# Eight raw weight slots in the expert stage, with gate and up rows dealt to partitions in pairs

### Which function is being tuned?

```python
grp_idx = argmax(x @ w_grp + b_grp)              # 4 groups
top_val, top_idx = top_k(in_group_logits, 2)     # 8 experts in a group
hg = einsum('td,edf->tef', x, w_gate)            # w_gate, w_up: (32, 2048, 256)
hu = einsum('td,edf->tef', x, w_up)
hid = silu(hg) * hu * combine[..., None]
y = einsum('tef,efd->td', hid, w_down)           # w_down: (32, 256, 2048)
```

### What does the change do?

Within the expert stage a unit's raw slot is its number modulo 8; the slots of `w_hi` and `w_lo` stay four. The four additional raw slots lie in the first 4096 columns of `work`, which held the normalised rows `xn` until they were split into `m_hi` and `m_lo`; the load of the first unit in slot 4 therefore waits for that split. A load in the stage waits for the unit eight before it.

A gate or up load took rows p and 128+p of its 256 to partition p, as two runs of 1 KB. It now takes rows 2p and 2p+1, one run of 2 KB. The columns of `m_hi` and `m_lo` are permuted in the same way when they are written, so that the products add up the same terms, and the product reads gate and up of a row half as two runs of 256 columns.

```diff
+DEEP = 8
+        more_raw = wk(0, RING * UNIT_K * W).rearrange("p (s r n) -> p s r n", s=RING, r=UNIT_K)
+        def raw_at(slot):
+            return raw[:, slot] if slot < RING else more_raw[:, slot - RING]
-        def load_unit(sp, fl, j, sources):
-            slot = (fl.u + j) % RING
-            sp.wait_ge(low_ready, fl.unit(j) + 1)
+        def load_unit(sp, fl, j, sources, behind=RING):
+            slot = fl.raw_slot(j)
+            sp.wait_ge(low_ready, fl.unit(j) + 1 + RING - behind)
...
-            act.wait_ge(raw_ready[slot], fl.turn(j))
+            act.wait_ge(raw_ready[rslot], fl.turn(j))
             act.wait_ge(unit_used, fl.unit(j) + 1)
-            act.activation(w_hi[:, slot], raw[:, slot], ACT.Copy).then_inc(high_ready, 1)
+            act.activation(w_hi[:, slot], raw_at(rslot), ACT.Copy).then_inc(high_ready, 1)
...
+        def by_half(w, slot, r):
+            return w[:, slot].rearrange("p a (r f) -> p a r f", r=UNIT_K)[:, :, r, :]
...
+        def by_unit(a):
+            return a.rearrange("p t (u r c) -> p (t u) r c", r=UNIT_K, c=P)
+        xn_by_unit = xn.rearrange("p t (u c r) -> p (t u) r c", r=UNIT_K, c=P)
-            act.activation(m_hi, xn, ACT.Copy).then_inc(m_split_hi, 1)
+            act.activation(by_unit(m_hi), xn_by_unit, ACT.Copy).then_inc(m_split_hi, 1)
-            pool.tensor_tensor(m_lo, xn, m_hi, ALU.subtract).then_inc(m_split_lo, 1)
+            pool.tensor_tensor(by_unit(m_lo), xn_by_unit, by_unit(m_hi), ALU.subtract).then_inc(m_split_lo, 1)
...
                     for j in range(UNITS):
+                        if j == RING:
+                            sp.wait_ge(m_split_lo, 1)
                         load_unit(sp, fl, j, [
-                            (m[bass.ds(row + j * UNIT_K * P, UNIT_K * P), :].rearrange("(r p) f -> p r f", p=P), None, a)
-                            for m, a in ((gates, 0), (ups, D_EXPERT))])
+                            m[bass.ds(row + j * UNIT_K * P, UNIT_K * P), :].rearrange("(p r) f -> p (r f)", p=P)
+                            for m in (gates, ups)], behind=DEEP)
...
-                    load_chunk(sp, fl, downs, g * (PER_GROUP * D_EXPERT), cp * (2 * W) + s * W)
+                    load_chunk(sp, fl, downs, g * (PER_GROUP * D_EXPERT), cp * (2 * W) + s * W, behind=DEEP)
```

More of the change, by code:

```diff
@@ L112, in __init__, with unit, slot, raw_slot @@
         self.u, self.c, self.terms = 0, 0, []
[L114 to L117, removed]
-        return v
+        self.ring, self.since, self.full = RING, 0, 0
+    def unit(self, j=0):
+        v = self.u + j
+        for reg, units, _, _ in self.terms:
+            v = reg * units + v
+        return v
+    def slot(self, j):
+        return (self.u + j) % RING
+    def raw_slot(self, j):
+        return (self.u + j) % self.ring
     def turn(self, j):
-        v = 32 * ((self.u + j) // RING) + 32
-        for reg, units, _ in self.terms:
-            v = reg * (units // RING * 32) + v
-        return v
+        before = self.full if self.raw_slot(j) < RING else 0
+        v = 32 * (before + (self.u + j - self.since) // self.ring) + 32
+        for reg, units, _, ring in self.terms:
+            v = reg * (units // ring * 32) + v
+        return v
+    def turns_of(self, ring):
+        assert self.u % DEEP == 0
+        self.full += (self.u - self.since) // self.ring
+        self.ring, self.since = ring, self.u
     def chunk(self):
         v = self.c
-        for reg, _, chunks in self.terms:
+        for reg, _, chunks, _ in self.terms:
             v = reg * chunks + v
@@ L138, in loop @@
     def loop(self, eng, trips, units, chunks):
-        assert units % RING == 0 and chunks % 2 == 0
+        assert units % self.ring == 0 and chunks % 2 == 0
         u, c = self.u, self.c
         with eng.Fori(0, trips) as i:
-            self.terms.append((i, units, chunks))
+            self.terms.append((i, units, chunks, self.ring))
             yield i
@@ L149, in optional @@
     def optional(self, eng, flag, units, chunks):
+        assert units % self.ring == 0
         u, c = self.u, self.c
@@ L154, in optional @@
         self.u, self.c = u, c
-        self.terms.append((flag, units, chunks))
+        self.terms.append((flag, units, chunks, self.ring))
 def program(nc, d, tab_at, out):
@@ L213, in program @@
         sub_gain = rows[:, 436:692]
-        raw_ready = [sem(f"raw_ready{i}") for i in range(RING)]
+        raw_ready = [sem(f"raw_ready{i}") for i in range(DEEP)]
         low_ready = sem("low_ready")
@@ L226, in program @@
         vecs_ready = sem("vecs_ready")
-        def load_unit(sp, fl, j, sources):
-            slot = (fl.u + j) % RING
+        more_raw = wk(0, RING * UNIT_K * W).rearrange("p (s r n) -> p s r n", s=RING, r=UNIT_K)
[4 more added lines that the diff above has]
+            sp.wait_ge(low_ready, fl.unit(j) + 1 + RING - behind)
+            for r, src in enumerate(sources):
+                sp.dma_start(raw_at(slot)[:, r, 0:src.shape[-1]], src).then_inc(raw_ready[slot], 16)
@@ L231, in load_unit, with load_halves @@
+        def load_halves(sp, fl, j, mats):
+            slot = fl.raw_slot(j)
             sp.wait_ge(low_ready, fl.unit(j) + 1)
[L232 to L236, removed]
+            for a, m in enumerate(mats):
+                sp.dma_start(raw_at(slot)[:, :, a * D_EXPERT:(a + 1) * D_EXPERT],
+                             m.rearrange("(r p) f -> p r f", p=P)).then_inc(raw_ready[slot], 16)
@@ L238, in load_chunk @@
+        def load_chunk(sp, fl, wt, row, c0, units=UNITS, n=W, behind=RING):
             for j in range(units):
-                load_unit(sp, fl, j, [(wt[bass.ds(row + (UNIT_K * j + r) * P, P), bass.ds(c0, n)], 0, n)
-                                      for r in range(UNIT_K)])
+                load_unit(sp, fl, j, [wt[bass.ds(row + (UNIT_K * j + r) * P, P), bass.ds(c0, n)]
+                                      for r in range(UNIT_K)], behind)
             fl.next(units)
         def high(act, fl, j):
-            slot = (fl.u + j) % RING
@@ L245, in high @@
-            act.wait_ge(raw_ready[slot], fl.turn(j))
+            slot, rslot = fl.slot(j), fl.raw_slot(j)
+            act.wait_ge(raw_ready[rslot], fl.turn(j))
             act.wait_ge(unit_used, fl.unit(j) + 1)
-            act.activation(w_hi[:, slot], raw[:, slot], ACT.Copy).then_inc(high_ready, 1)
+            act.activation(w_hi[:, slot], raw_at(rslot), ACT.Copy).then_inc(high_ready, 1)
         def low(dve, fl, j):
-            slot = (fl.u + j) % RING
+            slot = fl.slot(j)
             dve.wait_ge(high_ready, fl.unit(j) + 1)
-            dve.tensor_tensor(w_lo[:, slot], raw[:, slot], w_hi[:, slot], ALU.subtract).then_inc(low_ready, 1)
+            dve.tensor_tensor(w_lo[:, slot], raw_at(fl.raw_slot(j)), w_hi[:, slot], ALU.subtract).then_inc(low_ready, 1)
@@ L269, in chunk_ps, with product @@
             return out_ps[(fl.c - 1 - chunks_after) % 2]
-        def product(pe, fl, acts, units=UNITS, n=W, tiles=NT, by_channel=False, hooks=None):
+        def product(pe, fl, acts, units=UNITS, n=W, tiles=NT, by_channel=False, hooks=None, halves=False):
             ps = out_ps[fl.c % 2]
@@ L291, in product @@
                             o = ps[:, t, 0:n]
-                            pairs = [(acts[0](k, t), w_hi[:, slot, r, 0:n]), (acts[0](k, t), w_lo[:, slot, r, 0:n]),
-                                     (acts[1](k, t), w_hi[:, slot, r, 0:n])]
+                            hi, lo = ((by_half(w, slot, r) if halves else w[:, slot, r, 0:n]) for w in (w_hi, w_lo))
+                            pairs = [(acts[0](k, t), hi), (acts[0](k, t), lo), (acts[1](k, t), hi)]
                             first = k == 0
@@ L913, in moe_pe @@
             pe.wait_ge(g_hi, i * 4 + 4)
-            product(pe, fl, gathered, tiles=1, hooks={1: turn_select})
+            product(pe, fl, gathered, tiles=1, halves=True, hooks={1: turn_select})
             with fl.loop(pe, PER_GROUP // 2 - 1, 2 * UNITS, 2) as ep:
                 for s in range(2):
-                    product(pe, fl, gathered, tiles=1, hooks={3: lambda: turn_hidden(ep * 2 + s, s)})
-            product(pe, fl, gathered, tiles=1, hooks={3: lambda: turn_hidden(PER_GROUP - 2, 0)})
+                    product(pe, fl, gathered, tiles=1, halves=True, hooks={3: lambda: turn_hidden(ep * 2 + s, s)})
+            product(pe, fl, gathered, tiles=1, halves=True, hooks={3: lambda: turn_hidden(PER_GROUP - 2, 0)})
             pe.wait_ge(hid_lo, i * 8 + PER_GROUP)
@@ L1210, in sp_rg @@
                     row = g * (2 * 256) + hh * 256
-                    load_unit(sp, fl, 0, [
-                        (m[bass.ds(row, 256), :].rearrange("(r p) f -> p r f", p=P), None, a)
-                        for m, a in ((ga, 0), (gx, 256))])
+                    load_halves(sp, fl, 0, [m[bass.ds(row, 256), :] for m in (ga, gx)])
                     fl.next(1)
@@ L1858, in _ @@
             sum_sp(sp, fl, d["w_out"][0], 0)
+            sp.wait_ge(low_ready, fl.unit() + RING)
```

(4 more changed lines are left out.)

### Where does the old version spend its time?

How to read it: one execution, slowest core, us unless ns; L and a number is a source line. 1 busy time by engine, 2 the same in 40 slices (tenths; PEclk the granted TensorE clock), 3 DMA queues, 4 the chain that set the end, 5 groups by cost and what they waited for, 6 DMA issues and landing times.

```text
span 2749.7 us, 39981 instructions
## 1 busy us (share of the span) xinstructions
PE 2466.4 (90%) x13274; PEld 2096.9 (76%) x13274; DVE 1751.1 (64%) x2261; ACT 1428.7 (52%) x1718; POOL 24.3 (1%) x26
## 2 busy tenths in 40 slices
PE   6999886888888888879799989999997889999999
PEld 6989775666566575658699979889896778888877
DVE  4565555776776777755576655767676556666654
ACT  4454343655656656654455634554544345555553
POOL 1000001000000000000000000000000000000000
PEclk9999897999999999989899999999998999999999
DMA  5445442887988878856345555444443355555555
GB/s 174 148 132 160 143 145 90 283 263 250 285 270 264 281 256 279 281 173 193 123 154 179 178 167 190 139 153 137 147 150 100 116 174 173 165 181 178 176 154 168
DMA packets 343993, 506.48 MB, mean 184 GB/s; under 512 B 30928, under 2 KB 168416, under 8 KB 343360
## 3 DMA queue, kind: packets, MB, share of 16 engines
q1 hardware_dynamic: 342496, 499.66, 57.4%
q0 software_dynamic: 1376, 5.24, 0.7%
HBM read 502.55 MB, written 2.10 MB: 184 GB/s over the span
## 4 chain that ended last, share of the span: by engine, by line
PE 64%; DMA 13%; DVE 9%; ACT 7%; issue 3%; DVEq 3%; SPq 2%; ACTq 1%; POOL 0%
PE out_ps L296 54%; DMA raw<-w_up 9%; DVE w_lo L252 5%; ACT w_hi L247 5%; DMA raw<-w_down 3%; PE mix L1279 3%; SPq L233 2%; PE mix L862 1%; DVE x_lo L369 1%; PE mix L382 1%; DVEq L1422 1%; PE mix L491 0%; PE mix L908 0%; ACT work L346 0%; PE out_ps L1947 0%
## 5 line engine op out<-in xcount | busy, mean ns | idle before, releaser
L252 DVE TENSOR_TENSOR w_lo<-raw,w_hi 128x1024 fp32r<-128x1024 f32 x948 | 1154.1, 1224 | 841.8 <-ACT w_hi L247 821.7
L247 ACT ACTIVATE w_hi<-raw 128x1024 fp32r<-128x1024 f32 x948 | 999.9, 1059 | 1071.1 <-PE out_ps L296 825.6
L296 PE MATMUL out_ps<-w_hi,x_hi 128*128 128x512 f32 x1728 | 710.2, 411 | 51.6 <-DVE w_lo L252 47.1
L296 PE MATMUL out_ps<-w_lo,x_hi 128*128 128x512 f32 x1728 | 680.9, 394 | 0.0
L296 PE MATMUL out_ps<-w_hi,x_lo 128*128 128x512 f32 x1728 | 680.5, 394 | 0.0
L296 PEld LDWEIGHTS out_ps<-w_hi,x_hi 128*128 128x128 f32 x1728 | 329.4, 191 | 172.1 <-DVE w_lo L252 109.9
L296 PE MATMUL out_ps<-x_hi,w_hi 128*128 128x256 f32 x1408 | 406.8, 289 | 12.6 <-DVE w_lo L252 10.5
L296 PE MATMUL out_ps<-x_hi,w_lo 128*128 128x256 f32 x1408 | 401.6, 285 | 0.0
L296 PE MATMUL out_ps<-x_lo,w_hi 128*128 128x256 f32 x1408 | 401.6, 285 | 0.0
L296 PEld LDWEIGHTS out_ps<-w_hi,x_lo 128*128 128x128 f32 x1728 | 328.2, 190 | 72.6
L296 PEld LDWEIGHTS out_ps<-w_lo,x_hi 128*128 128x128 f32 x1728 | 329.2, 191 | 58.0
(11 more groups left out here) (366 smaller groups left out, 1874.7 us busy)
## 6 DMA issues: line engine op xcount, KB each, us to landing
raw<-rec_w_in SPq DMA_DIRECT2D x384, 256.0 KB, 2.9
raw<-w_gate SPq DMA_DIRECT2D x256, 256.0 KB, 3.5
raw<-w_up SPq DMA_DIRECT2D x256, 256.0 KB, 4.1
raw<-w_down SPq DMA_DIRECT2D x256, 256.0 KB, 3.9
raw<-att_w_in SPq DMA_DIRECT2D x256, 256.0 KB, 2.8
raw<-w_in SPq DMA_DIRECT2D x128, 256.0 KB, 2.9
raw<-rec_w_out SPq DMA_DIRECT2D x128, 256.0 KB, 3.4
raw<-w_out SPq DMA_DIRECT2D x64, 256.0 KB, 3.4
```

What stands on the lines that cost most here:

```text
L247: act.activation(w_hi[:, slot], raw[:, slot], ACT.Copy).then_inc(high_ready, 1)
L252: dve.tensor_tensor(w_lo[:, slot], raw[:, slot], w_hi[:, slot], ALU.subtract).then_inc(low_ready, 1)
L296: mm = pe.matmul(o, lhs, rhs, start=first and q == 0, stop=k == last and q == 2, skip_group_check=by_channel)
```

### What were the times without the change?

| | before |
|---|---|
| time, median of 3 runs (range) | 2746.72 us (2742.11 to 2749.67) |
| profiled execution: its time, its span | 2749.67 us, 2749.7 us |
| TensorE matmul busy over the span | 2466.4 us, 90% |
| VectorE busy | 1751.1 us, 64% |
| ScalarE busy | 1428.7 us, 52% |
| chain that ended last, DMA part | 13% (`raw<-w_up` 9%, `raw<-w_down` 3%) |
| HBM read | 502.55 MB |
| DMA packets under 2 KB | 168416 of 343993 |
| loads of w_gate, w_up, w_down | 256 each, 256 KB each; 3.5, 4.1 and 3.9 us to landing |

### What was expected?

The prediction took the DMA engines to bound the expert stage: 635 us for 384 units plus 20 to 25 us for group ends and start, about 660 in place of 750 us. It forecast 2660 us, range 2635 to 2705.

### Did it help?

Change in run time: -5.5%.

| | before | after |
|---|---|---|
| time, median | 2748.19 us | 2596.05 us (2594.96 to 2597.83) |
| ratio, 95% interval | 1 | 0.9449 [0.9433, 0.9466] |
| first product to last scatter in the expert stage | 751.2 us | 596.6 us |
| TensorE matmul, busy share of the span | 90% | 93% |
| DMA's part of the chain that ended last | 13% | 1% |

The change takes 152 us off. The whole of it lies in the expert stage: its first product begins at 448.29 us and its last scatter at 1044.92 us. What follows takes 1548.3 us where it took 1547.0. The 3 us ahead of the stage are spread between runs: over the eight kernels traced here the first product begins between 448.3 and 452.4 us. In the views PE is TensorE (PEld its weight loads), DVE is VectorE, ACT ScalarE, POOL GpSimd and SPq the queue of SyncE.

The account below looks back on a forecast made before the run.

Parts of the forecast that it names:

- a slot is never awaited: Expert stage: with eight slots the load goes out four units sooner, so no load waits for its slot.
- The circle through four slots: Expert stage: load, rounding and subtraction take 7.51 us a turn, 1.88 us a unit, about 721 of the stage's 750 us.
- Dealing rows in pairs: Gate and up loads: runs of 2 KB alone should bring little per byte, full share being 318 against 315 GB/s.
- What binds next: Expert stage with eight slots: DMA engines bind at about 317 GB/s, 1.65 us a unit, 635 us for 384 units.
- The 20 to 25 us for group ends and start: Expert stage: four group ends, where gathers and scatters outlast the loads, and the start cost perhaps 20 to 25 us.
- The way to the other side: 0.89 is all the engines give, and GpSimd's permuted split delays the first gather some 8 us: about 2755 us; no separate chance.

### Why was the prediction right in its direction and too small in its size?

The main cause of the measured 152 us is the depth of the ring: with eight raw slots a load no longer waits for ScalarE and VectorE to be through with the unit four before it, so the loads leave the path and TensorE sets the pace of the expert stage. With the eight slots alone, and the rows dealt to partitions as before, the kernel took 2603.58 us against 2743.68 us of the kernel before on the same chip, 140 of the 152 us. With the rows in pairs (one run of 2 KB for a partition in place of two of 1 KB) but four units in the circle it took 2740.1 us. With eight slots SyncE still waited 151 us in the stage for VectorE to give a slot back, where the prediction said that a slot is never awaited; but this was because the loads had run ahead of TensorE, and no engine waited for them.

The circle through four slots (a load lands, ScalarE rounds, VectorE subtracts, the next load goes out: 7.51 us for four units). Right. It also gave what lies between: with six units in the circle the kernel took 2604.98 us, with five 2659.31 us, where the steady stretch moved 332 GB/s, 1.58 us a unit. A deeper ring pays until its circle divided by the slots is shorter than the slowest engine's time for a unit, here 1.39 us of TensorE. Six units come within 9 us of eight (ratios to the kernel before 0.9472 and 0.9449, with intervals that overlap).

Dealing rows in pairs brings little. Right, but for another reason than the one given. The prediction said that the form of the run doesn't matter per byte, since expert and down stretches both scaled to some 317 GB/s. With TensorE and VectorE relieved of most of their work, runs of 1 KB stopped at 348 GB/s (the kernel took 2562.79 us) and runs of 2 KB at 387 (2528.6 us). It matters, then, but in the full kernel the eight slots hold enough in stock to cover most of the lag of runs of 1 KB, and the pairs are worth about 8 us (2603.58 against 2596.05 us, measured at different times; by the two ratios to the kernel before 0.4%, with intervals that lie just apart).

What binds next. This is the step that failed. The prediction said: "In the steady stretch they are 0.89 busy at 283 GB/s, so full share would be some 318 GB/s", and took 1.65 us for a unit from it, 635 us for the stage's 384 units. The changed kernel moved 378 GB/s in a steady stretch of 40 us at a share of 1.04, and TensorE never waited there: the pace was TensorE's 1.394 us a unit (376 GB/s) and not the loads' 1.65. The share isn't a fraction of what the engines can deliver: it is the time that packets took, it read 1.02 in 10 us at 352 GB/s, and at the ceiling it read 1.05 with runs of 2 KB and 1.10 with runs of 1 KB. The jagged slices of the kernel before had shown that its loads weren't at a ceiling. Its 1 us slices from 480 to 520 us go from 179 to 366 GB/s, a queue that runs dry and fills, whereas at the ceiling all 40 stay between 345 and 353 (runs of 1 KB) or 379 and 393 (runs of 2 KB).

With the right bound, and with durations read from the changed kernel, the sum comes out: 384 units at TensorE's 1.366 us are 524 us. For each of 4 groups, 8 gathers of 0.84 us, 8 scatters of 0.46, 8 pairs of transposes of 0.22 and the selection's 1.1 make 13 us, in all 53; four waits at the group ends for `e_lo` are 13. That is 590 of the measured 596.6 us. The loads weren't far from binding: their ceiling of 387 GB/s would give 1.355 us a unit, 3% less than TensorE's 1.394. The prediction had TensorE's 1.36 us a unit in hand and judged it not to be the bound because of the 1.65.

The 20 to 25 us for group ends and start. Too small as well: above the units' 524 us the stage took 72, the 53 and 13 us of the sum and some 6 that it doesn't place. With TensorE as the pace all its gathers, scatters and transposes lie on the path, and not only what outlasts the loads.

The way to the other side (0.89 as all that the engines give, and a late split on GpSimd). Neither came. The engines gave 378 GB/s in place of 283. The split on GpSimd with its strided rows took 9.08 us where it had taken 8.82, and the first gather wasn't later (433.43 us, and 436.63 before).

The Trainium skill, "DMA: Bandwidth & Descriptors", section "Where 436 GB/s comes from", states about 358 GB/s for one core, half of the 716 GB/s of an HBM stack that two cores share, and says that this side binds a load from HBM; with that as the bound a unit would take 1.46 us (an estimate from the page). For one core at work the trace doesn't agree, and the measurement decides: with TensorE and VectorE relieved, loads from HBM held 386 to 387 GB/s for 100 us on end. What two cores at work would each get, no run here shows.

### What carries over to other kernels?

Work out a ring's circle (landing, every engine that must be through with the slot, the issue), divide it by the slots, and compare it with the slowest engine's time for a unit; add slots until it is shorter, and no more. Don't extrapolate a DMA share to 1 to get a ceiling: if GB/s jump from slice to slice, the queue is waiting and the ceiling is unknown; a ceiling shows as a flat rate while landing times grow. Where an unknown ceiling decides between two bounds, give both sums, here 660 us by the loads and 590 us by TensorE, and let the range hold both.

### What did the runs show of the hardware?

- With one core at work and loads issued by SyncE, the ceilings are flat and repeat: 348 GB/s with gate and up in runs of 1 KB, 386 to 387 GB/s in runs of 2 KB, and the latter both where the 256 rows of a load lie together in HBM (gate, up) and where each run of 2 KB is followed by 6 KB that isn't read (`w_down`, 386 GB/s). A single slice of 1 us can read more behind a pause, up to 412 GB/s with six units in the circle, so a ceiling is read from a stretch. A run of 1 KB takes 2.94 ns and one of 2 KB 5.29 ns over the 16 engines together. The difference of 2.35 ns for 1024 bytes is 436 GB/s, and 0.59 ns, the time of some 257 bytes at that rate, is left as a cost for each run. This is two numbers fitted by two numbers. The Trainium skill, "DMA: Bandwidth & Descriptors", section "Where 436 GB/s comes from", states the first one, 435 GB/s, as the ceiling of the fabric; the fitted 436 agrees, while no stretch of 20 us here moved more than 388. Its section "Why small descriptors are slow (HBM only)" states a fixed cost of about 3 cycles for a packet, against beats of 32 bytes, and 32 bytes more for the descriptor of each operation, together 4 beats (an estimate from the page); the 257 bytes here are 8 such beats, so the runs don't agree with that size.
- The DMA share went up to 1.10. At the ceiling with runs of 1 KB it reads higher than with runs of 2 KB at a lower rate, so it can't rank two kernels.
- Landing of a load of 256 KB grew from 3.5 and 4.1 us (four units in the circle) through 3.8 to 4.9 (five), 4.1 to 5.2 (six) and 4.2 to 5.1 (eight, TensorE setting the pace), to 6.5 and 8.6 us (eight, at the ceiling).
- TensorE's granted clock fell when it had less to do: 0.60 and 0.63 of its full 2.4 GHz in the stretch where only one matmul of three was left, a mean over its two levels of 1.2 and 2.4 GHz (it was busy for 29.71 and 26.81 of the 40 us), against 1.00 in the same stretch of the changed kernel, where it was never idle.
